# First pair of FFN weight units multiplied with the unnormed input

**Trace summary.** How to read it: one execution, slowest core, us unless ns; L and a number is a source line. 1 busy time by engine, 2 the same in 40 slices (tenths; PEclk the granted TensorE clock), 3 DMA queues, 4 the chain that set the end, 5 groups by cost and what they waited for, 6 DMA issues and landing times.

```text
span 1222.8 us, 22111 instructions
## 1 busy us (share of the span) xinstructions
PE 1173.1 (96%) x8695; PEld 1113.5 (91%) x8695; DVE 727.2 (59%) x1106; ACT 362.4 (30%) x575; POOL 431.5 (35%) x205
## 2 busy tenths in 40 slices
PE   4899999999999998999998989999999999999996
PEld 1799999999999998898876669999999999999996
DVE  4898888888757636587698469773223232222215
ACT  4422211222122224556344353342221222111112
POOL 0244344433444433233242023334333443333333
PEclk9899999999999998999998999999999999999998
DMA  9355545545444434122120012222222222222323
GB/s 372 145 201 171 157 156 173 167 167 159 130 150 120 150 88 139 53 69 70 53 77 1 10 35 69 69 70 87 86 86 85 75 80 86 71 83 75 91 73 100
DMA packets 40307, 131.34 MB, mean 107 GB/s; under 512 B 4976, under 2 KB 8192, under 8 KB 38976
## 3 DMA queue, kind: packets, MB, share of 16 engines
q1 hardware_dynamic: 40256, 130.63, 33.2%
HBM read 127.25 MB, written 3.36 MB: 107 GB/s over the span
## 4 chain that ended last, share of the span: by engine, by line
PE 79%; issue 10%; DVE 4%; POOL 3%; ACT 1%; DMA 1%; SPq 0%; POOLq 0%; DVEq 0%; ACTq 0%
PE acc L917 62%; PE acc L1262 8%; POOL w_lo L450 3%; DMA ada_units<-w_ada_units_in 1%; DVE top L1732 1%; PE aux L939 1%; PE acc L1034 1%; DVE score L1735 1%; PE aux L1166 1%; PE acc L960 1%; PE acc L1296 1%; PE aux L1197 1%; PE aux L1114 1%; PE acc L1329 1%; PE aux L1181 0%
## 5 line engine op out<-in xcount | busy, mean ns | idle before, releaser
L450 POOL TENSOR_TENSOR w_lo<-raw,w_hi 128x1024 fp32r<-128x1024 f32 (+2 forms) x179 | 407.1, 2275 | 713.2 <-ACT w_hi L540 713.2
L540 ACT ACTIVATE w_hi<-raw 128x1024 fp32r<-128x1024 f32 (+2 forms) x179 | 173.3, 968 | 697.3 <-PE acc L917 619.2
L917 PE MATMUL acc<-h_hi,w_hi 128*128 128x288 f32 x1280 | 274.5, 296 | 1.9 <-POOL w_lo L450 1.9
L917 PE MATMUL acc<-h_hi,w_lo 128*128 128x288 f32 x1280 | 274.4, 295 | 0.0
L917 PE MATMUL acc<-h_lo,w_hi 128*128 128x288 f32 x1280 | 273.9, 295 | 0.0
L917 PEld LDWEIGHTS acc<-h_hi,w_hi 128*128 128x128 f32 x1280 | 206.1, 189 | 2.5 <-issue 2.1
L917 PEld LDWEIGHTS acc<-h_lo,w_hi 128*128 128x128 f32 x1280 | 206.1, 189 | 0.0
L917 PEld LDWEIGHTS acc<-h_hi,w_lo 128*128 128x128 f32 x1280 | 205.6, 188 | 0.0
L1552 DVE CUSTOM_DVE_ANT_0 aux<-ada,cond_all 128x1024 f32<-128x1024 f32 x112 | 191.4, 1709 | 23.1 <-issue 14.8
L917 PE MATMUL acc<-g_lo,w_hi 128*128 128x288 f32 x660 | 141.9, 296 | 0.0
L917 PE MATMUL acc<-g_hi,w_hi 128*128 128x288 f32 x660 | 141.9, 296 | 0.0
(11 more groups left out here) (274 smaller groups left out, 1387.7 us busy)
## 6 DMA issues: line engine op xcount, KB each, us to landing
ada<-w_ada_rows_in SPq DMA_DIRECT2D x56, 512.0 KB, 3.6
raw<-w_gate_in SPq DMA_DIRECT2D x44, 512.0 KB, 4.1
raw<-w_up_in SPq DMA_DIRECT2D x44, 512.0 KB, 3.5
raw<-w_down_in SPq DMA_DIRECT2D x32, 384.0 KB, 3.1
raw<-w_in_in SPq DMA_DIRECT2D x21, 512.0 KB, 3.5
raw<-w_down_in SPq DMA_DIRECT2D x32, 320.0 KB, 2.9
ada_units<-w_ada_units_in SPq DMA_DIRECT2D x8, 1024.0 KB, 17.4
raw<-w_out_in SPq DMA_DIRECT2D x8, 512.0 KB, 3.7
```

Source lines behind the costliest of these rows:

```text
L450: pool.tensor_tensor(w_lo[:, slot, 0:nk, :], raw[:, slot, 0:nk, :], w_hi[:, slot, 0:nk, :].bitcast(F32), ALU.subtract).then_inc(split, 1)
L540: act.activation(w_hi[:, slot, 0:nk, :], raw[:, slot, 0:nk, :], ACT.Copy).then_inc(rounded, 1)
L917: ins = pe.matmul(acc[:, 2 * b + half, 0:HALF], w[:, slot, n, :], a(k)[:, HALF * half:HALF * (half + 1)], start=first and n == 0 and m == ...
```

**Starting point.**

| what | value |
|---|---|
| time, median of 3 runs | 1226.85 us (1223.21 to 1227.94) |
| profiled execution: time, span | 1224.62 us, 1222.8 us |
| granted TensorE clock, mean | 0.983 |
| TensorE matmul busy | 1173.1 us (96%) |
| VectorE busy | 727.2 us (59%) |
| GpSimd busy | 431.5 us (35%) |
| ScalarE busy | 362.4 us (30%) |

**Task.**

```python
mod = jax.nn.silu(c) @ w_ada + b_ada
sh1, sc1, gt1, sh2, sc2, gt2, sh3, sc3, gt3 = jnp.split(mod[:, None, :], 9, axis=-1)
h = _rmsnorm(x, g_ffn1) * (1 + sc1) + sh1       # x * rsqrt(mean(x*x) + EPS) * g
x = x + 0.5 * gt1 * (jax.nn.silu(h @ w1_gate) * (h @ w1_up)) @ w1_down
```

**Modification.** The first pair of units is multiplied with x times scale (unnormed, h = x * scale, split into high and low), with two more columns that hold the shift; the outputs are multiplied by the reciprocal root mean square afterwards (`late`), and the shift's product is added. TensorE runs the four groups' rows and columns between these products, and the mean square behind the first group's columns. The normed tiles are made in the same place behind all unnormed ones, and the second pair of units (2 and 3) runs over them as they come ready, into the other accumulators. The rest of the conditioning starts two hidden units later, and so ends in the last chunks of the down projection; the load of the conditioning row is issued once all four groups have landed.

```diff
@@ -357,11 +359,19 @@
 
             def load_ffn(n, first, down_first):
                 w_gate, w_up, w_down = I[f"w{n}_gate"], I[f"w{n}_up"], I[f"w{n}_down"]
-                with sp.Fori(1 if n == 1 else 0, NF) as f:
+                def load_hidden(f):
                     load(f * 2 + first, first % 2, w_gate[f])
                     load(f * 2 + (first + 1), (first + 1) % 2, w_up[f])
-                    if n == 1:
-                        load_pair(f)
+
+                if n == 1:
+                    load_hidden(1)
+                    load_hidden(2)
+                    with sp.Fori(1, NF - 2) as p:
+                        load_hidden(p + 2)
+                        load_pair(p)
+                else:
+                    with sp.Fori(0, NF) as f:
+                        load_hidden(f)
 
                 def load_down(i, j):
                     for q, (k0, nk) in enumerate(DOWN_PARTS):
...
@@ -392,6 +404,8 @@
             load(FFN1 + 1, 1, I["w1_up"][0])
             for n in (2, 3):
                 load_units(n)
+            for n in range(KD):
+                sp.wait_ge(units_in[n], 16)
             sp.dma_start(cond_all[:, :, :].rearrange("p s k -> p (s k)"), I["cond_row"].to_broadcast([P, 2 * D])).then_inc(cond_row_in, 16)
             load_pair(0)
             load_ffn(1, FFN1, DOWN1)
@@ -577,38 +591,33 @@
             def norm(n, shift_at):
 
                 act.preload_act_table(ACT.Sqrt)
-                if n:
-                    last_squares(n)
-                    unnormed(n, KD - 1)
+                last_squares(n)
+                unnormed(n, KD - 1)
                 rms(n)
                 first = Z0 if n == 1 else FFN2
-                if n:
-                    round_next(first + 2)
+                round_next(first + 2)
                 if n == 2:
                     act.preload_act_table(ACT.Silu)
                     silu_late(0)
                     round_next(first + 3)
                 for k in range(KD):
-                    if n == 0:
-                        for row in {0: (0, 1), 2: (2,), 6: (3,)}.get(k, ()):
-                            act.wait_ge(row_made, row + 1)
-                            act.activation(start_row[:, row % 2, :], aux[:, 2 + row % 2, :], ACT.Copy).then_inc(row_kept, 1)
-                        if k < 2:
-                            round_next(k)
-                        act.wait_ge(shift_ready, k // 2 + 1)
                     if n == 1 and k == 2:
                         round_next(first + 3)
                     if n == 2 and k in (2, 4):
                         round_next(first + 4 + (k - 2) // 2)
                     act.wait_ge(scaled, KD * n + k + 1)
-                    if n and k < KD - 1:
+                    if k < KD - 1:
                         act.wait_ge(late_used, (KD - 1) * (n - 1) + k + 1)
-                    elif n:
+                    else:
                         act.wait_ge(used, first + 2 * n + CREDIT)
-                    for s, cols in enumerate((slice(0, NPROMPT), slice(NPROMPT, T))):
-                        ins = act.activation(h_hi[:, k, cols], scaled_x[k % 3][:, cols], ACT.Identity,
-                                             bias=mod[:, shift_at + k, s:s + 1])
-                    ins.then_inc(shifted, 1)
+                    shifted_tile(k, shift_at)
+
+            def shifted_tile(k, shift_at):
+
+                for s, cols in enumerate((slice(0, NPROMPT), slice(NPROMPT, T))):
+                    ins = act.activation(h_hi[:, k, cols], scaled_x[k % 3][:, cols], ACT.Identity,
+                                         bias=mod[:, shift_at + k, s:s + 1])
+                ins.then_inc(shifted, 1)
 
             def ffn(n, first, down_first, next_size):
 
@@ -619,11 +628,27 @@
                     act.wait_ge(g_full, f + (done + SPARE))
                     act.activation(halves(tmp_a[:, 0, :]), accumulator(0), ACT.Silu).then_inc(silu_ready, 1)
 
+                def silu_corrected(arrived):
+                    act.wait_ge(arrived, 3 if n == 2 else 1)
+                    for sample, cols in enumerate((slice(0, NPROMPT), slice(NPROMPT, T))):
+                        ins = act.activation(tmp_a[:, 0, cols], tmp_a[:, 0, cols], ACT.Silu,
+                                             bias=from_shift[:, 0, sample:sample + 1])
+                    ins.then_inc(silu_ready, 1)
+
+                def silu_beside():
+                    act.wait_ge(used, first + 3 + CREDIT)
+                    act.wait_ge(g_full, 1 + (done + SPARE))
+                    act.activation(halves(tmp_a[:, 0, :]), wide(0), ACT.Silu).then_inc(silu_ready, 1)
+
                 if n == 2:
                     silu_late(1)
                 else:
                     act.preload_act_table(ACT.Silu)
-                with act.Fori(0 if n == 1 else 1, NF // 2 - 1) as i:
+                    silu_corrected(start_late)
+                    round_next(first + 4)
+                    silu_beside()
+                    round_next(first + 5)
+                with act.Fori(1, NF // 2 - 1) as i:
                     for s in range(4):
                         round_unit(i * 32 + 16 * ((first + s) // 2 + 2), i * 4 + (first + 2 + s), (first + s) % 2)
                         if s % 2 == 0:
@@ -655,6 +680,7 @@
             act.wait_ge(cond_in, 16)
             act.wait_ge(scond_zero, 1)
             act.activation(scond[:, :, 0:2], cond[:, :, :], ACT.Silu).then_inc(cond_ready, 1)
+            act.preload_act_table(ACT.Sqrt)
             act.wait_ge(consts_ready, 2)
             for k in range(KD):
                 act.wait_ge(x_in, 16)
@@ -666,7 +692,50 @@
                     for half in range(2):
                         cols = slice(HALF * half, HALF * (half + 1))
                         act.activation(tmp_b[:, 1, cols], x[:, k, cols], ACT.Square).then_inc(last_square, 1)
-            norm(0, 0)
+            def row_copy(n):
+
+                act.wait_ge(row_made, n + 1)
+                act.activation(start_row[:, n % 2, :], aux[:, 2 + n % 2, :], ACT.Copy).then_inc(row_kept, 1)
+
+            def start_unnormed(k):
+
+                act.wait_ge(start_scaled, k // 2 + 1)
+                for sample, cols in enumerate((slice(0, NPROMPT), slice(NPROMPT, T))):
+                    ins = act.activation(h_hi[:, k, cols], x[:, k, cols], ACT.Copy, scale=mod[:, KD + k, sample:sample + 1])
+                ins.then_inc(start_rounded, 1)
+
+            def start_normed(k):
+
+                act.wait_ge(scaled, k + 1)
+                if k < KD - 1:
+                    act.wait_ge(start_used, k + 1)
+                else:
+                    act.wait_ge(used, 2 + CREDIT)
+                shifted_tile(k, 0)
+
+            row_copy(0)
+            start_unnormed(0)
+            start_unnormed(1)
+            round_next(0)
+            rms(0)
+            row_copy(1)
+            round_next(1)
+            start_unnormed(2)
+            start_unnormed(3)
+            row_copy(2)
+            start_unnormed(4)
+            start_unnormed(5)
+            row_copy(3)
+            start_unnormed(6)
+            start_unnormed(7)
+            for k in range(3):
+                start_normed(k)
+            round_next(2)
+            for k in range(3, 6):
+                start_normed(k)
+            round_next(3)
+            start_normed(6)
+            start_normed(7)
             act.wait_ge(cond_row_in, 16)
             act.activation(cond_all[:, :, :], cond_all[:, :, :], ACT.Silu).then_inc(cond_all_ready, 1)
             ffn(1, FFN1, DOWN1, KD)
@@ -987,11 +1056,8 @@
                     pe.wait_ge(g_full, f + (done + SPARE))
                     product(f * 2 + (first + 1), (first + 1) % 2, 1, tokens(h_hi), tokens(h_lo), range(KD))
 
-                pe.wait_ge(silu_ready, done + SPARE)
-                pe.wait_ge(g_full, done + SPARE)
                 if n == 1:
-                    product_pair(first, h_ready, 0, tokens(h_hi), tokens(h_lo), beside=last_row)
-                    hidden(1)
+                    product_pair(first + 2, h_ready, 0, tokens(h_hi), tokens(h_lo), aux)
                 else:
                     unnormed_pair(2, first, last=False)
                     unnormed_pair(2, first + 2, aux)
@@ -1053,7 +1119,8 @@
 
                 pe.wait_ge(row_kept, n + 1)
                 pe.wait_ge(small_in, 48)
-                pe.wait_ge(rms_ready, 2)
+                if n:
+                    pe.wait_ge(rms_ready, 2)
                 if n >= 2:
                     pe.wait_ge(shift_ready, n - 1)
                 for u in range(4):
@@ -1073,19 +1140,42 @@
                                     start=(k < 4), stop=(k >= 4), skip_group_check=True)
                 ins.then_inc(row_made, 1)
 
-            def last_row():
-
-                start_rows(3)
-                start_columns(3)
+            def start_product(b, k):
+
+                if k == 0:
+                    pe.wait_ge(split, b + 1 + CREDIT)
+                pe.wait_ge(start_ready, k + 1)
```

(92 more changed lines are left out.)

**Forecast.** TensorE bounds from 42.5 us, so the fifth unit's start counts: last unnormed tile 49.5, plus 11.8 tiles and 4.7 stalls to 66.0, 4.8 to 70.8, ScalarE's line to 73.0, 5.6 us late. Predicted 1232.5 us, range 1228 to 1239.

**Effect.** Slower: a run takes 0.66% more time than it did.

The changed kernel takes 1233.79 us (median of 5 runs, 1231.79 to 1238.63), the kernel before 1227.94 us beside it (1223.21 to 1228.43). The ratio is 1.0066, 95% interval 1.0043 to 1.0090: about 8 us slower (5 to 11). The ratios in this document are not the quotients of the two medians, from which they differ by up to 0.2%; here the medians lie 5.9 us apart. The time lies within the range that was given.

The account below looks back on a forecast made before the run.

Parts of the forecast that it names:

- the start of the fifth unit: Behind the second pair, where TensorE then runs without idle time: 67.4 us before, 73.0 after, 5.6 us late.
- The first pair: First two weight units: products start near 27.5 instead of 33.75 us, but the pair ends near 53.5, as before (53.2).
- The last unnormed tile: Last unnormed low tile for the first pair, behind a chain through PE, ScalarE and VectorE: estimated at 49.5 us.
- The tiles and the stalls: VectorE behind the last unnormed tile: 13 tiles, 11.8 us, and two stalls under GpSimd's low halves, 4.7 us; ready near 66.0.
- The end of the second pair: TensorE behind the last normed tile: six steps of six matmuls, 4.8 us, ending the pair at 70.8 us.
- a clock of 0.73: TensorE's clock from 33.75 to 42.5 us before; such a clock could add more time, no size given.
- ScalarE's line: Behind the second pair's end: Silu tables, conditioning's Silu, fifth unit's rounding and low half, 2.2 us, to 73.0 us.

**Why the prediction was right.**

**The main cause.** The change adds a second set of tiles: eight unnormed ones for the first pair of units, and then still eight normed ones for the second pair. They stand one behind the other on VectorE, and GpSimd's low halves of the second pair's weights stop VectorE twice among them. With the normed tiles left out the kernel took as long as before (ratio 1.0000, interval 0.9981 to 1.0018, against 1.0066 with them).

**What bounds.** The prediction took the start of the fifth unit as the measure, since TensorE has no idle time in the products behind it: 67.4 us before by its estimate (67.80 in the trace), 73.0 after (74.72). That held: the 2,976 matmuls behind take 396.54 us before and 396.25 us after. 6.9 us of the profile's 8.7 us are there by then.

**The first pair.** It was forecast to gain nothing although its products start earlier, as it needs all eight tiles from a chain over three engines. The last unnormed tile was estimated at 49.5 us and came at 49.73; the pair's end at 53.5, and it came at 54.11 (53.20 before).

**The tiles and the stalls.** The forecast was 13 tiles at 0.905 us and two stalls, 4.7 us, the last normed tile at 66.0 us. It came at 65.87. The stalls measure about 1.9 and 2.1 us, 4.0 together (2.87 and 3.03 us in place of 0.95 and 0.94), since each began somewhat behind GpSimd's start (at 52.60 under the low half from 52.26, and at 59.87 under the one from 59.41 us). Told apart, the stalls weigh more than the number: with all tiles made, but GpSimd's two low halves left out, the kernel took 1228.17 us, ratio 1.0009 (0.9987 to 1.0031), and the tiles behind the last unnormed one were ready in 12.14 us in place of 16.14. A tile at its own length takes two operations of 0.95 us, little more than the 1.6 us (an estimate, 12 matmuls of 0.133 us) in which TensorE uses up a tile for two units, so the tiles alone nearly hide behind the products; two stops of 2 us don't. "SBUF — State Buffer" of the Trainium skill, section "Who interferes with whom", states that a VectorE instruction with two inputs in SBUF and a GpSimd instruction that reads SBUF exclude each other, the later one being blocked until the other ends. The trace agrees: the 2.87 us operation began at 52.60 us under a low half that ran from 52.26 to 54.73 us, and both stops are gone when the low halves are left out.

**Where a size was off.** The end of the second pair was put 4.8 us behind the last normed tile, at 70.8 us, by six steps at full rate; it came at 74.88 us, 9.0 us behind it. TensorE had stood idle for 2.93 us and then ran at the lower clock level from 62.29 to 68.22 us, where two matmuls take 0.48 us in place of 0.27; it also had a backlog when the last tile came. With 20 more matmuls in that gap the clock stayed at 1.00 and the pair ended 6.6 us behind the last tile (69.41 against 62.81 us), so of the 4.2 us that were missing about 1.8 are backlog and 2.4 the clock. The prediction's sum has no term for either, although a stretch of before (33.75 to 42.50 us) had shown a clock of 0.73. The next term had the opposite error: 2.2 us were put on ScalarE's line (table loads, Silu, rounding, low half) behind the pair's end. In the changed kernel that line ends first, and the fifth unit's rounding waits 1.19 us for TensorE. The two hide one another: with TensorE kept at work in the gap ScalarE's line took over, and only 1.4 us were won by the profile (ratio 1.0059, 1.0038 to 1.0079). So the sum, 5.6 us late, was 1.3 us short of the 6.9 us in the trace; that it came so close is in part luck, since one term was over 4 us too small and the next over 2 us too large.

**What stays open.** Behind the fifth unit the profiles differ by 1.8 us more. It is not the FFN, nor the conditioning that now ends in its down projection: from the fifth unit to GpSimd's clearing of `attn` in the mixer both take the same, 592.7 us before and 592.6 after.

```profile
660.48 2.24 POOL L497 MEMSET attn<- 128x2560 f32 x1
713.81 1.15 POOL L501 CAST mixed_hi<-z 128x1152 fp32r<-128x1152 f32 x1 [51.09 <-ACT o_tok L851]
```

```profile
667.32 2.24 POOL L511 MEMSET attn<- 128x2560 f32 x1
722.06 1.15 POOL L515 CAST mixed_hi<-z 128x1152 fp32r<-128x1152 f32 x1 [52.50 <-ACT o_tok L920]
```

From there to the rounding of the mixer's output it is 53.3 us before (first two lines) and 54.7 after (last two), and 52.1 to 58.2 us in the four runs of the changed kernel with one edit at the start, which have the same code there; so these 1.4 us can't be told from the spread of single executions. The last 0.4 us come behind it. The 8 us of the ratio have an interval of 5 to 11 us.

"ScalarE: Activation LUTs" of the Trainium skill, section "What ACT_TABLE_LOAD costs", gives 1283 ns for a table load, and about 1380 ns for a drain that comes with every switch to another set. The traces agree with the first, 1.28 us each time. They don't show the second, and the measurement decides: behind the load at 64.06 us the next operation starts at 65.36, 1.30 us later (in the run without the two low halves). Two loads, with the conditioning's Silu of 1.92 us between, are what stands next in line once the tiles are out of the way.

**What to carry to other kernels.**

Work that is made twice so that a first product can start earlier has to fit in the time in which the consumer is busy, and the time of the engine that makes it must include its stops: here eight extra tiles alone were nearly hidden (1228.17 us, ratio 1.0009, with the stops gone), and two stops of 2 us under another engine's instruction made them the limit. Measure such a change at the point from which the bounding engine runs on without a stop (here the fifth unit's start, with 397 us of products behind it), not at the point where the first product starts. Where two limits lie close together (low clock and ScalarE's line), taking away one gives only the distance to the next.

**What the runs showed of the hardware that was not expected.**

The clock behind the same wait was not the same in every run. TensorE waits 2.69 us for the third unnormed tile in the changed kernel and in the one with 20 more matmuls in a later gap, whose programs are the same up to there. The changed kernel's clock in the stretch around it:

```profile
27.00:37.00 10.00, 7.31 (x38) 5.13 (x41) 7.99 (x11) 1.82 (x5) 2.37 (x1) 0.69 0.71 288
```

and that of the other:

```profile
27.00:37.00 10.00, 7.31 (x57) 5.45 (x55) 7.82 (x10) 2.41 (x5) 2.08 (x1) 1.00 0.76 302
```

With it the third group's row took 3.34 us in the one and 1.92 us in the other, and the last unnormed tile came at 49.73 and 46.62 us: 18.16 and 15.42 us behind that wait, so 2.7 of the 3.1 us are from a clock that fell in one run and not in another. A wait of 2.08 us at 48.93 us left the clock of the changed kernel at 1.00; behind the same wait it fell to 0.50 with the 20 matmuls and to 0.52 without the two low halves. GpSimd is slowed in turn: its low half takes 2.36 us alone, and 2.75 us where it began behind an operation of VectorE.
